# Decoder layer on one core: router logits taken ahead of the norm's gain and bias, and a reordered lead-in of the experts

## Chip, core and metric

The kernel runs on one core of a Trainium2 chip. The metric is the device time of one launch in microseconds (us). PE is the matmul engine, PEld its weight load, DVE the vector engine, ACT the scalar engine, POOL GpSimd; SP and the queues of ACT and POOL issue DMAs.

## What is computed

One decoder layer on 1024 tokens of width 1024, in float32: a token mixer (gated convolution, stick-breaking attention, chunked gated linear attention) with a common input and output projection, a residual layer norm, and a grouped top-2 mixture of 16 experts with a second residual layer norm. What matters here:

```python
mix = concat([y_conv, y_sb, y_gla]) @ w_out
x = layer_norm(ALPHA * x + mix, ln1_g, ln1_b)      # (x - mu) * rsqrt(var + eps) * g + b
scores = sigmoid(t @ router_w)                     # t = x, (1024, 1024) @ (1024, 16)
sel = scores + router_bias                         # best group of 4 experts by its two best, then top 2 in it
gate = one_hot(top_idx) * (top_w / sum(top_w))
for e in range(16):
    h = silu(t @ w1[e]) * (t @ w3[e])              # 1024 -> 512
    y = y + gate[:, e:e+1] * (h @ w2[e])           # 512 -> 1024
x = layer_norm(ALPHA * x + y, ln2_g, ln2_b)
```

## The kernel before

Every engine has its own hand-written program, and the orders within an engine are fixed by hand; engines wait for each other through counting semaphores. Large products are done in three matmuls from a high and a low part of each operand (`mm3`): ACT writes the high part, DVE subtracts to get the low one.

**Output projection and first norm.** A loop over 8 tiles of 128 tokens (`NT`), with two tiles more for what trails. PE does the 48 matmuls of tile i into two banks, DVE adds the residual (L1599), takes the statistics (`norm_stats`), ACT turns the variance into a reciprocal root by Ln and Exp (L1348, L1350), and DVE normalises (L1602), multiplies by `ln1_g` and adds `ln1_b` (both L1607). The semaphore `x1_ok` counts these three steps of each tile. SP then stores the tile to `x1_scratch` and `sum_scratch`. One or two tiles later PE transposes the finished tile (L941), ACT copies it to `x1T` (L1344), PE multiplies by the router weights `rw` into four groups of partitions (L977), ACT copies to `lgS` (L1329), and PE sums the four groups by a matmul with a 0/1 matrix `gsum` (`sum_groups`, L932). Short `spin` matmuls on zeros (L717) fill PE's waits.

**Router.** When all 8 tiles' logits are in `pa_`, ACT takes Exp of them (L1355), DVE makes the sigmoid by adding 1 and a reciprocal (L1639, L1640), ranks groups and experts in some 25 small operations, and PE counts tokens of each expert (L989 to L992). Every expert has 160 slots: 128 rows A and 32 spare rows B, which are spread as quarters of rows over 128 partitions. For the first three experts (`DIRECT`) the slots' token numbers don't come from the list in DRAM: DVE writes a one-hot matrix (`slot_hits`, L1675), PE multiplies it with the token numbers (`slot_tokens`, L1002, L1006), DVE turns these into row numbers (`slot_rows`, `firstA` and `firstB`). For all others DVE makes each token's two rows and gates (`row_gates`), and POOL scatters them to the list `slot_tokens` by 16 indirect DMAs (`scatter`, L579, 8 for each of a token's two choices).

**Expert blocks.** `pe_block(b)` does, in order: the products of the spare rows with w1 and w3 from unsplit weights (`spare_gu`, L1033), those of the rows A (`rows_gu` 0 and 1, 24 mm3 matmuls each), the transpose of `hB` (L1058), the transposes of the next expert's gathered rows (`x_transposes`, L1022, from `xgA` and `xgB`), the transposes of `hA` (L1063), the spare rows' second product (L1075) and the rows' second product. DVE and ACT split the 12 pieces of each expert's weights (`piece_hi` L1322, `piece_lo` L1624), the first four of an expert in the block ahead. In block 0 PE also does `slot_tokens(2)` between the two `rows_gu`, and DVE `slot_hits(2)` and `slot_rows(2)`.

**POOL's order.** Gather of expert 0 (`xgA`, then `xgB`, L596), 8 scatters, gather of expert 1, 8 scatters, gather of expert 2 (each gather after the transposes of the one before, since there is one `xgA` and one `xgB`), a wait for the scatters, then `pool_pass`: tables of experts 0 and 1 from the list (L605, L607), the quarter numbers (L613), gates and `add_rows(0)` (scale and scatter-add of the outputs, L636 to L646), tables 2 and 3, and only then `gather(3)` (L620, L621), `add_rows(1)`, and a loop of `step`. A step loads the table of expert b, sets the gates of b-2, gathers b, and adds the rows of b-2. An expert's outputs are in `yA`, `yB`; the blocks from 2 on write them only when all adds before have landed (`y_out`), and with gates from `slotG`.

Of the kernel before, what the change touches and what calls it, by code (L numbers as in the profile page):

```python
# [26 lines left out]
P = 128  # L27
# [104 lines left out]
def build(nc, I, out):  # L132
    ctx = ExitStack()
    with ctx:
# [86 lines left out]
        x1 = at("x1", 128 * K, [P, 2, D])  # L221
        x1T = at("x1T", 136 * K, [P, NK, P])
# [5 lines left out]
        def small(name, shape, dt=F32):  # L228
# [6 lines left out]
        rw = small("rw", [P, NK, TR])  # L235
        lgS = small("lgS", [P, P])
# [18 lines left out]
        slotG = small("slotG", [P, 2])  # L255
# [42 lines left out]
        xgA = rt("xgA", 6 * K, [P, D])  # L298
        xgB = rt("xgB", 10 * K, [P, DQ])
# [34 lines left out]
                  "x1t_ps x1t_ev lg_ps gsum_ok lgm_ps lg_ev rexp_ok route_step mask_ok pos_ps route_ok tokc_ok idb_ok skey_ok oneh_ok idxq_ok sids_ps sids_ok first_ok idl_z idl_st0 idl_st1 idx_in pool_go zrow_in xg_in slot_ok y_gated "  # L334
# [60 lines left out]
        def experts_of(eng, j, block):  # L395

            block(NE * j, True)
# [122 lines left out]
        def _(pool):  # L520
# [29 lines left out]
            for g in range(4):  # L550
                pool.wait_ge(S["gsum_ok"], 2 + g)
                pool.affine_select(gsum[:, :], gsum[:, :], [[-1, NE]], ALU.not_equal, 1.0, base=-TR * g, channel_multiplier=1)\
                    .then_inc(S["gsum_ok"], 1)
            pool.iota(zidl[:, :, 0], [[1, TW]], base=T, channel_multiplier=0).then_inc(S["tokc_ok"], 1)
# [26 lines left out]

            for s in range(2):
# [3 lines left out]
            for b in range(DIRECT):  # L586
                if b < 2:
                    pool.wait_ge(S["first_ok"], 2 * b + 2)
                if b:
                    scatter(b - 1)  # L590
                if b == 2:
                    pool.wait_ge(S["first_ok"], 2 * b + 2)
                if b:
                    pool.wait_ge(S["xtr_ps"], NXR * b)
                for buf, src, ids in ((xgA, x1_dram, firstA), (xgB, x1_quarters, firstB)):
                    pool.indirect_dma_start(buf[:, :], None, src, bass.IndirectOffsetOnAxis(ids[:, b:b + 1], 0)).then_inc(S["xg_in"], 16)  # L596
# [12 lines left out]
            def quarters(r, b, loaded=1):  # L609

                pool.wait_ge(S["idx_in"], 16 * (1 + NQ) * (b + loaded))
# [3 lines left out]
            def gather(r, b):  # L615

                pool.wait_ge(S["idxq_ok"], b + 1)
                pool.wait_ge(S["xtr_ps"], NXR * b)
                pool.sem_inc(S["pool_go"], 1)
                pool.indirect_dma_start(xgA[:, :], None, x1_dram, bass.IndirectOffsetOnAxis(tab[r][:, 0:1], 0)).then_inc(S["xg_in"], 16)  # L620
                pool.indirect_dma_start(xgB[:, :], None, x1_quarters, bass.IndirectOffsetOnAxis(tabQ[r][:, 0:1], 0)).then_inc(S["xg_in"], 16)  # L621

            def gates(r, b):

                pool.tensor_copy(slotG[:, :], tab[r][:, 1:4:2].bitcast(F32)).then_inc(S["slot_ok"], 1)

            def add_rows(r, b, buf=0):
# [7 lines left out]
                if first_block(b):  # L635
                    pool.tensor_scalar(yB[:, :], yB[:, :], slotG[:, 1:2], None, ALU.mult).then_inc(S["y_gated"], 1)  # L636
# [6 lines left out]
                if first_block(b):  # L643
                    pool.tensor_scalar(yA[:, :], yA[:, :], slotG[:, 0:1], None, ALU.mult).then_inc(S["y_gated"], 1)
# [11 lines left out]
            def pool_pass(j):  # L656
                b0 = NE * j
                load_table(0, b0)
                load_table(1, b0 + 1)
                quarters(0, b0, 2)  # L660
                quarters(1, b0 + 1)
                if not isinstance(j, int):
                    gather(0, b0)
                    gather(1, b0 + 1)
                gates(0, b0)
                if isinstance(j, int):
                    add_rows(0, b0)
                    gates(1, b0 + 1)
                load_table(2, b0 + 2)
                load_table(3, b0 + 3)  # L670
                quarters(2, b0 + 2, 2)
                quarters(3, b0 + 3)
                if not isinstance(j, int):
                    gather(2, b0 + 2)
                    add_rows(0, b0)
                    gates(1, b0 + 1)
                gather(3, b0 + 3)
                add_rows(1, b0 + 1, 1)
# [33 lines left out]
        def _(pe):  # L712
# [217 lines left out]
            def sum_groups(c):  # L930
                pe.wait_ge(S["lg_ev"], c + 1)
                pe.matmul(pa_[:, c * NE:(c + 1) * NE], lgS[:, :], gsum[:, :], start=True, stop=True).then_inc(S["lg_ps"], 1)  # L932

            for i in range(NT + 2):
                if i >= 2:
                    c = i - 2
                    pe.wait_ge(S["x1_ok"], 3 * c + 3)
                    if c >= 1:
                        pe.wait_ge(S["x1t_ev"], c)
                    for k in range(NK):  # L940
                        last = pe.transpose(pz[1][:, k * P:(k + 1) * P], x1[:, c % 2, k * P:(k + 1) * P], ident[:, :])  # L941
# [26 lines left out]
                if i >= 2:  # L968
                    c = i - 2
                    if c == 0:  # L970
                        pe.wait_ge(S["lnp_in"], 16 * 4)
                        pe.wait_ge(S["gsum_ok"], 6)
                        pe.wait_ge(S["o_ev"], NPR)
                    pe.wait_ge(S["x1t_ev"], c + 1)
                    for k in range(NK):
                        g = k % 4
                        last = pe.matmul(po[TR * g:TR * g + TR, 0:P], rw[:, k, :], x1T[:, k, :], start=(k < 4), stop=(k >= NK - 4),  # L977
# [7 lines left out]
            spin(34)  # L985
# [12 lines left out]
            def slot_tokens(b):  # L998
# [10 lines left out]
                if b:  # L1009
# [799 lines left out]
```

## Time and profile before

| what | value |
|---|---|
| median of 3 runs | 1015.3 us (1013.67 to 1017.0) |
| the profiled execution, its own time | 1015.48 us |
| its span in the trace | 1013.8 us |
| PE busy | 939.5 us (93%) |
| DVE busy | 607.0 us (60%) |
| ACT busy | 475.8 us (47%) |
| POOL busy | 201.5 us (20%) |
| share of PE in the chain that ended last | 78% |
| mean granted clock of PE | 0.968 |

The span is what the trace covers, the run's own time has some 1.7 us more around it. A timeline row gives the start of an operation in us from the span's start and its duration; a matmul's duration is longer than its distance to the next one, since they are pipelined, so distances between starts are the better measure on PE. "Idle before" names the wait that ended last.

### The profile page before, as it was taken

The numbers are of one execution on the slowest core, as the hardware profiler recorded it, in microseconds if no ns is written. First come the engines' busy times: TensorE is split into PE (matmuls) and PEld (weight loads), VectorE is DVE, ScalarE is ACT, GpSimd is POOL, SyncE is SP. The second block draws the span as 40 slices with busy tenths as digits, with TensorE's granted clock in tenths as the row PEclk, the third lists the DMA queues.
The fourth block names the chain that finished last, engine by engine and source line by source line (L and its number), as shares of the span: only waits on it lengthen the run. The fifth ranks groups of instructions, "written<-read, shape, count | busy, mean of one in ns | idle before, by whom it ended". The sixth has DMA issues, their size and how long they took to land.

```text
span 1013.8 us, 19150 instructions
## 1 busy us (share of the span) xinstructions
PE 939.5 (93%) x7424; PEld 759.2 (75%) x7424; DVE 607.0 (60%) x793; ACT 475.8 (47%) x758; POOL 201.5 (20%) x244
## 2 busy tenths in 40 slices
PE   9998989998999999979998899899999999999940
PEld 7777988995777777768886668688888888888820
DVE  3201733654564655676656946677777777777728
ACT  3312422224564564561113245666666666666614
POOL 2000000000000000020000276653333443332116
PEclk9999999998999999989999999999999999999975
DMA  9201021001010031049532189999999999999656
GB/s 258 59 21 42 21 63 42 1 2 42 22 42 22 22 74 42 1 143 378 192 127 85 32 193 327 281 327 319 329 321 311 314 321 316 310 320 317 196 144 257
DMA packets 102665, 168.18 MB, mean 166 GB/s; under 512 B 25776, under 2 KB 49328, under 8 KB 102608
## 3 DMA queue, kind: packets, MB, share of 16 engines
q1 hardware_dynamic: 88768, 145.05, 42.9%
q0 software_dynamic: 10800, 21.17, 8.9%
q10 hardware_dynamic: 3040, 1.19, 0.4%
q8 instruction: 37, 0.61, 0.3%
q14 instruction: 20, 0.16, 0.0%
HBM read 142.84 MB, written 24.54 MB: 165 GB/s over the span
## 4 chain that ended last, share of the span: by engine, by line
PE 78%; DVE 7%; DMA 4%; ACT 4%; POOL 4%; issue 2%; SPq 0%; POOLq 0%; ACTq 0%; DVEq 0%
PE bank L703 13%; PE bank L705 12%; PE bank L704 12%; PE pz L703 6%; PE pz L704 6%; PE pz L705 6%; PE pz L1033 5%; PE pz L876 3%; PE pz L1075 3%; PE bank L889 2%; PE bank L903 2%; POOL slot_tokens L579 1%; DMA tab<-slot_tokens 1%; PE bank L1022 1%; DVE cstat L1773 1%
## 5 line engine op out<-in xcount | busy, mean ns | idle before, releaser
L1624 DVE TENSOR_TENSOR el<-er,eh 128x1024 fp32r<-128x1024 f32 x192 | 225.2, 1221 | 53.6 <-ACT eh L1322 53.0
L1322 ACT ACTIVATE eh<-er 128x1024 fp32r<-128x1024 f32 x192 | 190.3, 1051 | 0.0
L1557 DVE TENSOR_TENSOR_SCAN Qs<-Qs 128x128 f32<-128x128 f32 (+7 forms) x48 | 65.0, 1355 | 78.4 <-ACT Qs L1237 78.4
L703 PE MATMUL bank<-xT_hi,w_hi 128*128 128x512 f32 (+1 forms) x264 | 106.6, 404 | 1.9 <-DVE xT_lo L1441 1.9
L705 PE MATMUL bank<-xT_hi,w_lo 128*128 128x512 f32 (+1 forms) x264 | 102.5, 388 | 0.0
L704 PE MATMUL bank<-xT_lo,w_hi 128*128 128x512 f32 (+1 forms) x264 | 102.3, 387 | 0.0
L703 PE MATMUL pz<-eh,xh 128*128 128x512 f32 x256 | 101.6, 397 | 0.0
L704 PE MATMUL pz<-el,xh 128*128 128x512 f32 x256 | 99.8, 390 | 0.0
L705 PE MATMUL pz<-eh,xl 128*128 128x512 f32 x256 | 99.7, 390 | 0.0
L548 POOL MEMSET rw<- 128x128 f32 x1 | 0.2, 204 | 434.1 <-ACT aT L1248 434.1
L703 PE MATMUL bank<-w_hi,xT_hi 128*128 128x384 f32 x192 | 65.8, 343 | 6.8 <-DVE w_lo L1429 5.5
L705 PE MATMUL bank<-w_hi,xT_lo 128*128 128x384 f32 x192 | 64.8, 337 | 0.0
L704 PE MATMUL bank<-w_lo,xT_hi 128*128 128x384 f32 x192 | 64.7, 337 | 0.0
L703 PEld LDWEIGHTS bank<-xT_hi,w_hi 128*128 128x128 f32 x264 | 50.5, 191 | 11.8 <-DVE xT_lo L1441 2.1
L1033 PE MATMUL pz<-er,xB 128*32 128x128 f32 x2048 | 59.2, 273 | 0.0
L1033 PEld LDWEIGHTS pz<-er,xB 128*32 128x32 f32 x2048 | 54.9, 110 | 5.5 <-issue 5.5
L705 PEld LDWEIGHTS bank<-xT_hi,w_lo 128*128 128x128 f32 x264 | 50.3, 190 | 10.6
L703 PEld LDWEIGHTS pz<-eh,xh 128*128 128x128 f32 x256 | 48.0, 188 | 12.8 <-issue 3.2
L704 PEld LDWEIGHTS bank<-xT_lo,w_hi 128*128 128x128 f32 x264 | 50.4, 191 | 8.8
L705 PEld LDWEIGHTS pz<-eh,xl 128*128 128x128 f32 x256 | 48.1, 188 | 10.2
L704 PEld LDWEIGHTS pz<-el,xh 128*128 128x128 f32 x256 | 48.1, 188 | 9.3
L703 PE MATMUL bank<-eh,hTh 128*128 128x512 f32 x128 | 51.7, 404 | 0.0
(274 smaller groups left out, 1831.3 us busy)
## 6 DMA issues: line engine op xcount, KB each, us to landing
er<-in_w_dram SPq DMA_DIRECT2D x192, 512.0 KB, 9.0
w_raw<-in_w_in_dram SPq DMA_DIRECT2D x21, 512.0 KB, 3.9
x_row<-in_x_dram SPq DMA_DIRECT2D x8, 512.0 KB, 9.0
xres<-in_x_dram SPq DMA_DIRECT2D x8, 512.0 KB, 5.8
x_scratch<-x SPq DMA_DIRECT2D x8, 512.0 KB, 2.8
sum_scratch<-x SPq DMA_DIRECT2D x8, 512.0 KB, 3.9
cx<-sum_scratch SPq DMA_DIRECT2D x8, 512.0 KB, 6.8
out_dram<-cx SPq DMA_DIRECT2D x8, 512.0 KB, 2.6
```

What stands on the lines that cost most here:

```text
L579: pool.indirect_dma_start(idl_dram, bass.IndirectOffsetOnAxis(rows_u[:, c, i:i + 1], 0), tokg[:, c, i, :], None, bounds_check=NROW - 1, oo ...
L703: pe.matmul(dst, lh, rh, start=(k == k_first), stop=False)
L704: pe.matmul(dst, lh, rl, start=False, stop=False)
L705: last = pe.matmul(dst, ll, rh, start=False, stop=(k == k_last))
L876: pe.matmul(pz[h][:, c:e], q[r, 0, own], q[r, 1, c:e], start=True, stop=(e < W), skip_group_check=True)
L889: last = pe.matmul(po[64 * h:64 * h + 64, 0:P], sv[:, j, (2 * p + h) * SB_D:(2 * p + h + 1) * SB_D], aT[:, h, j, :], start=(j == 0), stop= ...
L903: last = pe.transpose(tr_bank[g % 2][:, (j % 4) * P:(j % 4 + 1) * P], Bs[:, n % 2, h, j * P:(j + 1) * P], ident[:, :])
L1033: last = pe.matmul(guB[g * TR:(g + 1) * TR, m * P:(m + 1) * P], xB[:, k, :], er[:, p, h * 512 + g * P:h * 512 + (g + 1) * P], start=(k == ...
L1075: last = pe.matmul(yB_bank[g * TR:(g + 1) * TR, :], hTB[:, f, :], er[:, p, g * DQ:(g + 1) * DQ], start=(f == 0), stop=(f == NF - 1), skip_ ...
L1322: act.activation(eh[:, p, :], er[:, p, :], ACT.Copy).then_inc(S["eh_ok"], 1)
L1557: dve.tensor_tensor_scan(Qs[:, h, 0:W][:, ::-1], Qs[:, h, 0:W][:, ::-1], Qs[:, h, 0:W][:, ::-1], 1.0, ALU.mult, ALU.min).then_inc(S["scan_ ...
L1624: dve.tensor_tensor(el[:, p, :], er[:, p, :], eh[:, p, :].bitcast(F32), ALU.subtract).then_inc(S["el_ok"], 1)
```

## The change

1. **Logits from normalised rows.** L1602 writes (x - mu) * rstd to a buffer of its own, `xn`. PE transposes `xn` once that is written (`x1_ok` 3c+1 in place of 3c+3). The router's weights are multiplied by the gain on POOL (`rwg`), and the bias's share `ln1_b @ router_w` (`crow`, 16 numbers) comes from eight one-row matmuls at tile 2 and an ACT copy; `sum_groups` adds it to each tile by a matmul with a row of ones. Gain and bias come as columns by two more DMAs on ACT's queue, of 4-byte elements (`gbcol`).
2. **Last tile's gain and bias on POOL**, in place of DVE.
3. **ACT and DVE around the last tile.** Of the first expert's weights, pieces 0 and 1 are split while DVE takes the last tile's statistics, and 2 and 3 after the router's Exp (DVE: after the first rows' low parts) instead of all four ahead of the last `x1T`. Exp, add and reciprocal are done for seven tiles and then for the last one.
4. **Spins.** `spin(34)` after the logits is `spin(30)`; the one after `slot_tokens(2)` in block 0 is gone.
5. **DVE's slot order**: `slot_hits(0)`, pass count, `slot_rows(0)`, `slot_hits(1)`, `slot_rows(1)`.
6. **Gathers.** Two buffers `xgAs`, `xgBs` for experts 0 and 1, two for `slotG`. The spare rows are gathered first; block 0 does `spare_gu` before the transposes of its rows A. Expert 1 is gathered ahead of all scatters, expert 2 behind them.
7. **Lead-in.** `pool_pass` loads tables 3, 0, 1, does `gather(3)` at once, then the gates of 0 and 1, `add_rows(0)`, table 2, `add_rows(1)`.

```diff
-        slotG = small("slotG", [P, 2])
+        slotGs = [small(f"slotG{r}", [P, 2]) for r in range(2)]
+        xgAs = [rt("xgA0", 6 * K, [P, D]), rt("xgA1", 42 * K, [P, D])]
+        xgBs = [rt("xgB0", 10 * K, [P, DQ]), rt("xgB1", 50 * K, [P, DQ])]
...
+            pool.wait_ge(S["lnp_in"], 16 * 6)
+            pool.tensor_tensor(rwg[:, :, :], rw[:, :, :], gbcol[:, 0, :].unsqueeze(2).to_broadcast([P, NK, TR]), ALU.mult).then_inc(S["gsum_ok"], 1)
...
+            for a, op in ((0, ALU.mult), (1, ALU.add)):
+                pool.wait_ge(S["x1_ok"], 3 * NT - 2 + a)
+                src = (xn, x1)[a]
+                pool.tensor_tensor(x1[:, 1, :], src[:, 1, :], lnp[:, a, :], op).then_inc(S["x1_ok"], 1)
...
+            first_gather(0)
+            pool.wait_ge(S["xg_in"], 16)
+            pool.wait_ge(S["xa_in"], 16)
+            first_gather(1)
+            scatter(0)
+            scatter(1)
+            pool.wait_ge(S["xtr_ps"], NXR)
+            pool.wait_ge(S["xg_in"], 48)
+            first_gather(2)
...
+                if isinstance(j, int):
+                    for r in (3, 0, 1):
+                        load_table(r, b0 + r)
+                    for r in (3, 0, 1):
+                        quarters(r, b0 + r, b0 + 3)
+                    gather(3, b0 + 3, 0, b0 + 1)
+                    gates(0, b0)
+                    gates(1, b0 + 1, 1)
+                    add_rows(0, b0)
+                    load_table(2, b0 + 2)
+                    quarters(2, b0 + 2, b0 + 4)
+                    add_rows(1, b0 + 1, 1)
...
+                pe.matmul(at_c, ones1[:, :], crow[:, :], start=True, stop=False, skip_group_check=True)
+                pe.matmul(at_c, lgS[:, :], gsum[:, :], start=False, stop=True, skip_group_check=True).then_inc(S["lg_ps"], 1)
...
-                    pe.wait_ge(S["x1_ok"], 3 * c + 3)
+                    pe.wait_ge(S["x1_ok"], 3 * c + 1)
...
+                        for k in range(NK):
+                            last = pe.matmul(pa_[0:1, 256:256 + NE], gbcol[:, 1, k:k + 1], rw[:, k, 0:NE], start=(k == 0), stop=(k == NK - 1))
...
-            spin(34)
+            spin(30)
...
-                if b:
-                    spin(34)
...
+            spin(34)
...
                 spare_gu(b)
+                if first_block(b):
+                    x_transposes(b, (0, 1))
                 pe.wait_ge(S["xTl_ok"], 2 * b + 2)
...
+            for a, name in enumerate(("ln1_g", "ln1_b")):
+                act.dma_start(gbcol[:, a, :], I[name][0].rearrange("(k p) -> p k", p=P), allow_slow_non_contiguous=True).then_inc(S["lnp_in"], 16)
...
-                if i == NT + 1:
-                    act.wait_ge(S["ob_ps"], 2 * NT)
-                    for p in range(4):
-                        piece_hi(0, p)
...
+                    if i == NT - 1:
+                        act.wait_ge(S["ob_ps"], 2 * NT)
+                        piece_hi(0, 0)
+                        piece_hi(0, 1)
...
+            exps(0, NT - 1)
             groups_out(NT - 1)
+            exps(NT - 1, NT)
+            piece_hi(0, 2)
+            piece_hi(0, 3)
...
-                dve.tensor_scalar(x1[:, s, :], x1[:, s, :], bna[:, 0:1], rst[:, 1:2], ALU.subtract, ALU.mult).then_inc(S["x1_ok"], 1)
+                dve.tensor_scalar(xn[:, s, :], x1[:, s, :], bna[:, 0:1], rst[:, 1:2], ALU.subtract, ALU.mult).then_inc(S["x1_ok"], 1)
...
-            for b in range(2):
-                slot_hits(b)
-            for b in range(2):
-                slot_rows(b)
-
+            slot_hits(0)
             link(dve.tensor_reduce(rmax[:, :], rpos[:, NT, :], AX.X, ALU.max))
...
+            slot_rows(0)
+            slot_hits(1)
+            slot_rows(1)
...
                 x_lo(b0, ROUNDS_FIRST)
                 if isinstance(j, int):
+                    piece_lo(0, 2)
+                    piece_lo(0, 3)
                     slot_hits(2)
```

## Rows read from the trace of the kernel before

**Rows 1.** Page: the span line.

```profile
span 1013.8 us, 19150 instructions
```

**Rows 2.** Chain of waits, 500 to 760 us: start, us, what.

```profile
648.90 5.04 DMA xgB<-x_scratch,tabQ
...
663.26 3.63 PE pz L1033 x128
```

**Rows 3.** Timeline of PE, two blocks: start, us, operation [idle before<-releaser].

```profile
569.26 7.38 PE L717 MATMUL pz<-zb 128*128 128x384 bf16 x34
576.48 0.38 PE L1022 MATMUL pz<-ident,xgB 128*128 128x128 f32 x2
...
577.66 3.70 PE L1033 MATMUL pz<-er,xB 128*32 128x128 f32 x128
...
587.48 5.70 PE L717 MATMUL pz<-zb 128*128 128x384 bf16 x34
...
598.48 0.27 PE L1058 MATMUL pz<-ident,hB 128*128 128x128 f32 x1
600.69 1.74 PE L1022 MATMUL bank<-ident,xgA 128*128 128x128 f32 x8 [1.95 <-DMA xgB<-x_scratch,firstB]
...
611.52 3.70 PE L1033 MATMUL pz<-er,xB 128*32 128x128 f32 x128
...
626.16 0.27 PE L1058 MATMUL pz<-ident,hB 128*128 128x128 f32 x1
...
635.44 3.70 PE L1033 MATMUL pz<-er,xB 128*32 128x128 f32 x128
```

**Rows 4.** Windows: us, busy of PE PEld DVE ACT POOL, clock, DMA, GB/s.

```profile
571.80:572.60 0.80, 0.80 (x4) 0.44 (x3) 0.70 (x4) 0.00 (x0) 0.62 (x1) 0.50 0.87 118
```

**Rows 5.** Timeline of PE, a steady output-projection tile.

```profile
520.57 0.29 PE L932 MATMUL bank<-gsum,lgS 128*128 128x16 f32 x2
520.79 0.64 PE L977 MATMUL bank<-x1T,rw 128*32 128x128 f32 x16
```

**Rows 6.** Timeline of PE, after the last output-projection tile.

```profile
550.67 1.64 PE L717 MATMUL bank<-zb 128*128 128x384 bf16 x9
```

**Rows 7.** Timeline of DVE, last norm, router, slot rows.

```profile
549.85 2.48 DVE L1607 TENSOR_TENSOR x<-x,lnp 128x1024 f32<-128x1024 f32 x2
...
558.94 0.29 DVE L1641 TENSOR_TENSOR rv<-rs,rb 128x128 f32<-128x128 f32 x1
...
567.11 1.49 DVE L1675 TENSOR_TENSOR oneh<-slot,skey 128x1280 bf16<-128x1280 f32 x1
...
569.88 0.21 DVE L1691 TENSOR_SCALAR firstB<-sids,quad 128x1 uint32<-128x1 f32 x1
```

**Rows 8.** Timeline of ACT, same stretch.

```profile
550.98 3.89 ACT L1322 ACTIVATE eh<-er 128x1024 fp32r<-128x1024 f32 x4
```

**Rows 9.** Lines, last 29 us: shapes xcount | busy, mean ns | idle before.

```profile
L695 POOL TENSOR_TENSOR cx<-cx,lnq 128x1024 f32<-128x1024 f32 x7 | 16.4, 2353 | 15.7 <-ACT cx L1420 15.7
...
L1787 DVE TENSOR_TENSOR cx<-cx,lnq 128x1024 f32<-128x1024 f32 x1 | 1.9, 1896 | 1.4 <-ACT cx L1420 1.4
```

**Rows 10.** Timeline of DVE, expert blocks 0 and 1.

```profile
577.96 1.29 DVE L1630 TENSOR_TENSOR xl<-bank,xh 128x512 fp32r<-128x512 f32 x2 [0.48 <-ACT xh L1362]
...
583.24 4.62 DVE L1624 TENSOR_TENSOR el<-er,eh 128x1024 fp32r<-128x1024 f32 x4
...
622.49 2.36 DVE L1624 TENSOR_TENSOR el<-er,eh 128x1024 fp32r<-128x1024 f32 x2 [1.32 <-ACT eh L1322]
```

**Rows 11.** Timeline of POOL, lead-in of the experts.

```profile
609.68 0.59 POOL L605 DMA_DIRECT2D tab<-slot_tokens  x1 [1.87 <-DMA slot_tokens<-tokg,rows_u]
...
622.74 2.83 POOL L636 TENSOR_SCALAR yB<-yB,slotG 128x256 f32<-128x256 f32 x1 [0.24 <-POOL slotG L625]
```

**Rows 12.** DMA queues, window 7 to 8 us.

```profile
q10 hardware_dynamic: 402, 0.02, 30.1%
```

**Rows 13.** Timeline of DVE, output-projection tile 1.

```profile
468.72 1.22 DVE L1583 TENSOR_TENSOR mixl<-mix,mixh 128x1024 fp32r<-128x1024 f32 x1
```

More of the change, by code:

```diff
@@ L235, in build @@
         rw = small("rw", [P, NK, TR])
+        rwg = at("rwg", C0 + 1024, [P, NK, TR])
+        ones1 = at("ones1", C0 + 512, [1, P])
+        gbcol = small("gbcol", [P, 2, NK])
+        crow = small("crow", [1, NE])
         lgS = small("lgS", [P, P])
@@ L395, in experts_of @@
         def experts_of(eng, j, block):
-            block(NE * j, True)
+            block(NE * j, True, 0, 1)
             block(NE * j + 1, True, 1)
@@ L657, in pool_pass @@
                 b0 = NE * j
[L658 to L662, printed above, removed]
+                if isinstance(j, int):
[10 more added lines that the diff above has]
+                    add_rows(1, b0 + 1, 1)
+                else:
+                    for r in range(4):
+                        load_table(r, b0 + r)
+                    for r in range(4):
+                        quarters(r, b0 + r, b0 + 4)
                     gather(0, b0)
-                    gather(1, b0 + 1)
-                gates(0, b0)
-                if isinstance(j, int):
+                    gather(1, b0 + 1, 1)
+                    gather(2, b0 + 2)
+                    gates(0, b0)
                     add_rows(0, b0)
[L668 to L678, printed above, removed]
+                    gates(1, b0 + 1, 1)
+                    gather(3, b0 + 3)
+                    add_rows(1, b0 + 1, 1)
                 with pool.Fori(1, NE // 4) as i:
@@ L940, in _ @@
                     for k in range(NK):
-                        last = pe.transpose(pz[1][:, k * P:(k + 1) * P], x1[:, c % 2, k * P:(k + 1) * P], ident[:, :])
+                        last = pe.transpose(pz[1][:, k * P:(k + 1) * P], xn[:, c % 2, k * P:(k + 1) * P], ident[:, :])
                     last.then_inc(S["x1t_ps"], 1)
@@ L976, in _ @@
                         g = k % 4
-                        last = pe.matmul(po[TR * g:TR * g + TR, 0:P], rw[:, k, :], x1T[:, k, :], start=(k < 4), stop=(k >= NK - 4),
+                        last = pe.matmul(po[TR * g:TR * g + TR, 0:P], rwg[:, k, :], x1T[:, k, :], start=(k < 4), stop=(k >= NK - 4),
                                          skip_group_check=True)
@@ L1350, in _, with exps @@
                     act.activation(rst[:, 1:2], rst[:, 0:1], ACT.Exp, scale=-0.5).then_inc(S["lrs_ok"], 1)
+            def exps(t0, t1):
+                act.wait_ge(S["lg_ps"], t1)
+                act.activation(rs[:, t0:t1, :], pa_[:, t0 * NE:t1 * NE].rearrange("p (i e) -> p i e", e=NE), ACT.Exp, scale=-1.0)\
+                    .then_inc(S["rexp_ok"], 1)
+            exps(0, NT - 1)
             groups_out(NT - 1)
-            for p in range(4, AHEAD):
-                piece_hi(0, p)
-            act.wait_ge(S["lg_ps"], NT)
-            act.activation(rs[:, :, :], pa_[:, 0:NT * NE].rearrange("p (i e) -> p i e", e=NE), ACT.Exp, scale=-1.0).then_inc(S["rexp_ok"], 1)
+            exps(NT - 1, NT)
+            piece_hi(0, 2)
+            piece_hi(0, 3)
             def x_hi(b, rounds, order=ROUNDS):
@@ L1632, in _ @@
             dve.wait_ge(S["ob_ps"], 2 * NT)
-            for p in range(AHEAD):
-                piece_lo(0, p)
-            dve.wait_ge(S["rexp_ok"], 1)
+            piece_lo(0, 0)
+            piece_lo(0, 1)
             dve.wait_ge(S["tokc_ok"], 13 + NQ)
@@ L1638, in _ @@
             dve.tensor_copy(idb[:, :, :], idf[:, :, :]).then_inc(S["idb_ok"], 1)
-            link(dve.tensor_scalar(rs[:, :, :], rs[:, :, :], 1.0, None, ALU.add))
-            link(dve.reciprocal(rs[:, :, :], rs[:, :, :]))
+            for part, (t0, t1) in enumerate(((0, NT - 1), (NT - 1, NT))):
+                dve.wait_ge(S["rexp_ok"], part + 1)
+                link(dve.tensor_scalar(rs[:, t0:t1, :], rs[:, t0:t1, :], 1.0, None, ALU.add))
+                link(dve.reciprocal(rs[:, t0:t1, :], rs[:, t0:t1, :]))
             link(dve.tensor_tensor(rsel[:, :, :].rearrange("p (i g) j -> p i (g j)", g=NGRP), rs[:, :, :], bc(rb[:, :], NT), ALU.add))
```

90 lines of the change are left out of this document (48 added, 42 removed).

## The prediction

> **What bounds the kernel now.** I read the page first: PE is busy 93% and carries most of the chain of waits, so an edit pays where PE idles, spins or waits, and an operation taken off another engine pays only if PE or the router's chain waits for it. Then the chain of waits from 500 to 760 us, then the timelines of the engines from the last output-projection tile to the fourth expert. The reader should see three stretches that are not plain PE work. From the last projection matmul to the first expert there is a serial chain over ACT, PE and DVE: ACT splits four pieces of weights in 3.89 us from 550.98 [rows 8] and only then copies the last `x1T`, and DVE reaches the first router operation behind the sigmoid at 558.94 [rows 7]. Block 0 is long: `spare_gu` to `spare_gu` takes 611.52 - 577.66 = 33.86 us against 635.44 - 611.52 = 23.92 in block 1 [rows 3]. And block 2 takes 663.26 - 635.44 = 27.82 [rows 2, 3], 3.9 too much, with the gather of expert 3 issued only about 647 and landing 5 us after 648.90 [rows 2].
>
> **PE before the last tile: +1.6.** The matmul with the row of ones is one more like L932, which takes 520.79 - 520.57 = 0.22 us of PE's order [rows 5]. Tiles 3 to 7 each have one, while PE never idles there: 1.1. The eight one-row matmuls stand in the same stretch. The router's eight take 0.64 [rows 5]; I take 0.5. Bounds: 0.5 if the new ones cost a quarter, 2.9 if each of the eight costs 0.22 too. The `rwg` product and the two DMA issues have tiles 0 to 2 to hide in.
>
> **The chain from the last tile to the sigmoid: -1.3.** DVE's 2.48 us for gain and bias [rows 7] leave PE's way, but the transposes of the last tile gain little: the nine spins that begin at 550.67 end at 552.31 [rows 6], where DVE's two products ended too (552.33). What pays is ACT: with its pieces elsewhere the last `x1T` starts about 553.1, not behind 554.87 [rows 8]. PE's six spins and a sum stand in the way until 554.5, so the last logits come 1.3 earlier, and splitting Exp and reciprocal saves 0.9 more, 2.2 in all. Against it stands POOL's new work. A product of 1024 columns takes it 2.35 us [rows 9], two take 4.7. DVE's only product at the end of the kernel that ran beside such a one took 1896 ns [rows 9], against 1.22 for the same size [rows 13]; and POOL's scaling of 256 columns from 622.74 took 2.83 us, ending 0.7 after the two DVE products of 2.36 from 622.49 [rows 10, 11]. So each waits for the other. POOL will start behind DVE's pieces 0 and 1, about 552.2, and end about 557.3, where DVE wants to add the router bias at 556.7. I take off 0.9 and keep 1.3. Bounds: 2.2 with no conflict; below, 0.
>
> The Trainium skill (SBUF — State Buffer, Who interferes with whom) says that a DVE instruction with two SBUF inputs and a GpSimd one that reads SBUF exclude each other for the whole instruction; the trace agrees in the two places above. By the rule the gain would be 1.3, without it 2.2.
>
> **Slot rows and spin: +1.6, and the early gather is hidden.** The four small operations of the pass count and the five of `slot_rows(0)`, about 0.2 each (0.21 for one, and both `slot_rows` fit between 568.60 and 570.09) [rows 7], now precede `slot_hits(1)`, so `slot_tokens(1)` and the spin behind it come 1.6 later in the chain. In the trace of before the transposes of the spare rows start at 576.48, right behind the spin (569.26 + 7.38) [rows 3]: the spin, not the gather, set the start. So they start at 576.48 - 1.3 + 1.6 = 576.8, though their rows land some microseconds sooner. `spare_gu` no longer waits for eight other transposes, 0.3: it starts at 577.7, as before. The 34 spins took 7.38 us where 34 in block 0 took 587.48 to about 592.9, 5.4 [rows 3], because the clock was granted at half, 1.2 GHz of 2.4, in the middle of them [rows 4]. It had fallen behind a stretch of short waits and tiny matmuls; the change makes that stretch 1.6 longer, so I keep the slow spin. With the full clock the start would be 1.9 earlier.
>
> **Block 0: -4.7.**
> (a) The transposes of rows A now follow `spare_gu`, and the first matmul of `rows_gu` waits for them, for ACT and for DVE's two low parts. From the spare transposes to the first low part it took 577.96 - 576.48 = 1.5, less 0.2 for the spare ones, and both low parts take 1.29 [rows 3, 10]: +2.6.
> (b) `spin(34)` behind `slot_tokens(2)`: -5.4.
> (c) PE no longer waits for expert 1's rows (idle 1.95 before the transposes at 600.69, which then ran 1.74 for a usual 1) [rows 3]. From the end of `rows_gu` to the next `spare_gu` before: 611.52 - 598.48 = 13.0; in block 1: 635.44 - 626.16 = 9.3 [rows 3]. That would be -3.7, but DVE is now late. From its first low part it has 1.3 for both, ten pieces at 4.62/4 = 1.155, the one-hot of 1.5 + 0.2, `hB`, and `slot_rows(2)` with 0.7 before `hA`: 15.1, and `hA` is done at 15.8 [rows 7, 10]. PE ends `rows_gu` 1.3 + 11 + 0.6 = 12.9 after the same point (block 1: 626.16 - 615.2 = 11) and its next transposes at 14.1 [rows 3]. PE waits 1.7: -2.0 remain. Before, pieces 2 and 3 were split ahead and this work lay beside the spins.
> Sum 2.6 - 5.4 - 2.0 = -4.8, taken as -4.7 for semaphores. Bounds: -6.5 without the wait at `hA`, -3 if PE's two gaps also cost a half clock.
>
> **Lead-in: -3.9, +0.5.** `gather(3)` no longer stands behind POOL's scaling and adds. The tables start about where they did (609.68, first use at 622.74 [rows 11]), one more table included gives 624.5; PE has transposed expert 2's rows by 623, so the gather lands near 631, long before block 2 wants it at 645. The whole 3.9 of block 2 goes. Behind POOL's new wait are the gates of 0 and 1, then `add_rows(0)`, table 2, `add_rows(1)`, table 4, `gather(4)`. ACT waits for the gates of 1 in block 1 about 2.5 us, hidden by the pieces it still has in hand. `add_rows(1)` comes about 647.5 and lands by 656, where ACT wants to write block 2's outputs at 649 and needs to be free by 656: its slack is just used up. `gather(4)` lands at 663 to 669, wanted at 669. For both I put 0.5; bounds 0 and the 3.9 that this stretch loses now.
>
> **Sum.** 1.6 - 4.7 - 3.9 + 0.5 = -6.5, where the chain's -1.3 and the +1.6 behind it cancel with the 0.3. The span goes from 1013.8 [rows 1] to 1007.3. The run profiled took 1015.48, 0.2 above the median of 1015.3, so I forecast 1015.3 - 6.5 = 1008.8. What a measurement can tell from no change is about 0.3%, 3 us.
>
> **Rivals.**
> *The clock stays high and POOL does not disturb (0.15).* No half clock in the spin (-1.9), no conflict (-0.9): 1006.0. For it: the fall depends on where the waits lie. Against: they get longer.
> *The lead-in only moves (0.20).* `gather(3)` is early, but POOL's adds, now behind it, hold ACT's outputs in block 2, or `gather(4)` is late, and most of the 3.9 comes back there; or the gaps in block 0 halve the clock. Price 3 to 4: 1012.3. For it: the margin of 0 above. Against: a steady step leaves POOL several microseconds per block.
> *Slower by the 4-byte loads (0.09).* `gbcol` is 2048 elements of 4 bytes behind the norm's parameters. DVE at tile 0 waits for it before its gain, and the low part of tile 2 (468.72 to 469.94) [rows 13] is queued behind; PE wants it about 471. Small packets moved at 402 per us beside full loads at the start [rows 12], so 2048 take 5 us and land about 465, in time. If each small one had to let a 4 KB packet of the weights pass, they would land 10 to 15 us later, and PE would wait for all beyond 467.5. From 474 on the gain is gone; at 482 the time is 1023.
> *The change does what it says but a term is smaller (in the forecast's range).* The spare rows' early gather is this case already: it is counted at nothing.
>
> The Trainium skill (DMA: Bandwidth & Descriptors, Queues, rings and completion order) states that an engine alternates between queues by packets of several descriptors; by that the loads land in time, as the row on small packets suggests, and the slower rival falls away.
>
> **Numbers.** The forecast holds 0.56: 1006.5 to 1011. The range that leaves out no more than 2 in 10 is 1004.5 to 1013. Faster by over 0.3%: the forecast, the first rival and half of the second, 0.81; the same, its other half, 0.10; slower 0.09.
>
> **What would show it.** PE's last projection matmul 1.6 later; DVE's bias add 1.3 earlier than that shift alone gives, with one DVE product lengthened beside POOL's; spare transposes right behind a spin of 7 us; a PE gap of 1.5 us between `spare_gu` and `rows_gu` and one of 1.7 before the `hA` transposes; blocks 1, 2 and 3 at 23.9. A gap of PE at tile 2, or a block 2 or 3 above 25, would make it wrong.

## The result, and the profile after

The changed kernel takes 1019.86 us (median of 27 runs, 1016.69 to 1025.06) against 1015.57 (27 runs beside it): ratio 1.0044, 95% interval 1.0031 to 1.0057. It is slower by 0.44%, where 1008.8 was forecast. The profiled execution, span 1021.1, took 1022.84 us, 3.0 above the median; part of that is the loss below, whose size varies from run to run. The execution profiled before was near its own median, so the traces below differ by 7.3 us of span where the medians differ by 4.3.

Stage by stage, from the first projection matmul (which itself came 1.36 us later, at 449.00 for 447.64; in the thirteen traces of the changed kernel and its variants it lies anywhere from 447.12 to 452.28, so this is no effect that one trace can show). The stages end where DVE adds the residual behind the last projection matmul, where DVE adds the router bias, and at the starts of `spare_gu`. "Again" is a second profiled execution of the same changed kernel, span 1018.0:

| stage | before | after | difference | forecast | again |
|---|---|---|---|---|---|
| first projection matmul to DVE's residual add behind the last one | 98.41 | 107.04 | +8.63 | +1.6 | 103.22 |
| to DVE's bias add | 12.89 | 11.97 | -0.92 | -1.3 | 11.97 |
| to `spare_gu(0)` | 18.72 | 19.72 | +1.00 | +1.3 | 21.20 |
| block 0 | 33.86 | 28.99 | -4.87 | -4.7 | 31.35 |
| block 1 | 23.92 | 23.94 | 0 | 0 | 23.93 |
| block 2 | 27.76 | 23.93 | -3.83 | -3.9 | 23.92 |
| block 3 | 23.94 | 29.95 | +6.01 | +0.5 | 28.63 |

Two stages hold nearly the whole miss: the projection tiles, and block 3.

**The projection tiles.** ACT's timeline with its DMA issues (ACTq), from the last of the loads of parameters to the mixer's high part of tile 1, before and then in the changed kernel:

```profile
455.21 0.60 ACTq L1314 DMA_DIRECT2D rb<-in_router_bias_dram  x1
455.86 1.06 ACT L1305 ACTIVATE mixh<-mix 128x1024 fp32r<-128x1024 f32 x1 [0.78 <-ACT mix L1255]
```
```profile
456.96 0.60 ACTq L1350 DMA_DIRECT2D gbcol<-in_ln_g_dram  x1
457.60 3.79 ACTq L1350 DMA_DIRECT2D gbcol<-in_ln_b_dram  x1
461.42 2.11 ACTq L1351 DMA_DIRECT2D rb<-in_router_bias_dram  x1
463.58 1.06 ACT L1340 ACTIVATE mixh<-mix 128x1024 fp32r<-128x1024 f32 x1 [6.75 <-issue]
```

The issue of a DMA is an instruction of ACT's own program. The first load of 1024 elements of 4 bytes went out in 0.60 us, the second took 3.79, and the small `rb` behind it 2.11 where it took 0.60 before. Only then comes the high part of tile 1. DVE and PE follow. The rows below are the first matmul of tile 1 in PE's timeline, and DVE's gain at tile 0, which waits for all six loads:

```profile
465.94 0.50 PE L727 MATMUL pz<-wo_hi,mixh 128*128 128x512 f32 x1 [4.18 <-DVE mixl L1630]
...
473.75 1.23 DVE L1654 TENSOR_TENSOR x<-xn,lnp 128x1024 f32<-128x1024 f32 x1 [3.58 <-DMA rb<-in_router_bias_dram]
```

PE, which has no wait at tile 1 before, stands 4.18. DVE's wait costs PE nothing here: PE has no wait at tile 2. The table of windows of PE (busy, granted clock, DMA share, GB/s) shows a second price behind PE's wait, half clock:

```profile
462.00:466.00 4.00, 0.06 (x1) 1.00 1.01 374
466.00:468.00 2.00, 2.00 (x6) 0.67 1.10 353
468.00:470.00 2.00, 2.00 (x6) 0.50 1.11 346
470.00:472.00 2.00, 2.00 (x10) 0.98 1.09 359
```

At 1.2 GHz of 2.4 from about 466.7 to 470 PE loses another 1.7 (its twelve matmuls to 470.39 take 4.45, and 2.73 at the usual 0.2275 each). The matmul with the row of ones is the third part (the rows of before are in [rows 5]):

```profile
516.45 0.39 PE L959 MATMUL bank<-crow,ones 1*128 1x16 f32 x2
516.77 0.40 PE L960 MATMUL bank<-gsum,lgS 128*128 128x16 f32 x2
517.10 0.64 PE L1008 MATMUL bank<-x1T,rwg 128*32 128x128 f32 x16
```

It moves the next by 0.32, L960 now takes 0.33 of the order, not 0.22, and the projection matmul ahead takes 0.32 for 0.23; L1008 comes every 13.16 us, against 12.64 before. That is 0.52 a tile.

**The chain behind the last tile.** DVE, then POOL, in the changed kernel (compare [rows 7, 8]):

```profile
556.04 0.69 DVE L1646 SCALAR_TENSOR_TENSOR x<-xres,pz 128x512 f32<-128x512 f32 x1 [4.65 <-PE pz L729]
559.71 4.52 DVE L1671 TENSOR_TENSOR el<-er,eh 128x1024 fp32r<-128x1024 f32 x2
564.15 2.32 DVE L1684 CAST idb<-idf 128x16 bf16<-128x16 f32 x1
568.01 0.29 DVE L1689 TENSOR_TENSOR rv<-rs,rb 128x128 f32<-128x128 f32 x1
```
```profile
559.96 3.19 POOL L594 TENSOR_TENSOR x<-xn,lnp 128x1024 f32<-128x1024 f32 x1 [81.25 <-DVE xn L1649]
563.22 3.21 POOL L594 TENSOR_TENSOR x<-x,lnp 128x1024 f32<-128x1024 f32 x1
```

Three DVE instructions, 6.8 us where they need 2.5, and two of POOL, 3.2 each where 2.35 were expected: each engine held the other. The ends interleave as if they took turns: POOL's first ends at 563.15, DVE's second piece 1.1 later at 564.23, POOL's second product at 566.43, and the cast at 566.47.

**The experts.** PE's starts (compare [rows 3]):

```profile
579.93 7.05 PE L741 MATMUL pz<-zb 128*128 128x384 bf16 x34
586.82 0.38 PE L1055 MATMUL pz<-ident,xgB 128*128 128x128 f32 x2
587.73 3.70 PE L1066 MATMUL pz<-er,xB 128*32 128x128 f32 x128 [0.53 <-ACT xB L1409]
594.03 0.50 PE L727 MATMUL pz<-eh,xh 128*128 128x512 f32 x1 [1.57 <-DVE xl L1677]
608.36 0.66 PE L1098 MATMUL pz<-ident,hA 128*128 128x128 f32 x4 [1.37 <-DVE hA L1788]
616.72 3.70 PE L1066 MATMUL pz<-er,xB 128*32 128x128 f32 x128
664.59 3.70 PE L1066 MATMUL pz<-er,xB 128*32 128x128 f32 x128
671.75 0.50 PE L727 MATMUL pz<-eh,xh 128*128 128x512 f32 x1 [1.88 <-DVE el L1671]
684.59 0.66 PE L1098 MATMUL pz<-ident,hA 128*128 128x128 f32 x4 [2.00 <-DVE hA L1788]
685.59 3.36 PE L1110 MATMUL pz<-er,hTB 128*32 128x256 f32 x32
694.54 3.70 PE L1066 MATMUL pz<-er,xB 128*32 128x128 f32 x128
```

Block 0 is what was forecast, gap for gap. Block 3 has two waits, 3.9 together, and a stretch at half clock (L1110 takes 3.36 for 1.93). POOL's timeline, then ACT's, shows why:

```profile
640.29 4.15 POOL L664 TENSOR_SCALAR yA<-yA,slotG 128x1024 f32<-128x1024 f32 x1
644.72 2.34 POOL L666 DMA_INDIRECT sum_scratch<-yA,tab  x1 [0.28 <-POOL yA L664]
646.47 1.25 POOL L624 DMA_DIRECT2D tab<-slot_tokens  x1
656.39 0.26 POOL L632 TENSOR_SCALAR tabQ<-tab,quad 128x1 uint32<-128x1 uint32 x1 [6.62 <-DMA tab<-slot_tokens]
659.18 1.58 POOL L666 DMA_INDIRECT sum_scratch<-yA,tab  x1 [0.30 <-issue]
671.60 1.08 POOL L640 DMA_INDIRECT xgA<-x_scratch,tab  x1 [1.01 <-POOL tabQ L632]
```
```profile
669.02 0.48 ACT L1436 ACTIVATE yB<-pz,slotG 128x256 f32<-128x256 f32 x1 [9.77 <-DMA sum_scratch<-yA,tab]
```

The adds of expert 1, issued at 659.18, land 9.8 us later. ACT stands for them, in front of block 2's outputs, from 659.25, and splits expert 3's weights late; PE's 1.88 is a wait for DVE's low part of such a piece.

### The profile page after: what moved, and what is told of

Its sections match the earlier page's. It is cut to its first block, busy times and chain, and to the rows that moved or that the text cites. A ratio compares the mean times of both kernels' runs of the same rounds, so it can differ in the third digit from the quotient of the medians.

```text
span 1021.1 us, 19160 instructions
## 1 busy us (share of the span) xinstructions
PE 940.4 (92%) x7418; PEld 759.1 (74%) x7418; DVE 609.5 (60%) x793; ACT 475.8 (47%) x760; POOL 218.1 (21%) x248
## 4 chain that ended last, share of the span: by engine, by line
PE 74%; DVE 8%; DMA 6%; POOL 4%; ACT 4%; issue 3%; ACTq 1%; SPq 0%; POOLq 0%; DVEq 0%
PE bank L727 12%; PE bank L729 12%; PE bank L728 12%; PE pz L727 6%; PE pz L729 6%; PE pz L728 6%; PE pz L1066 4%; PE pz L900 3%; PE pz L1110 3%; PE bank L913 2%; PE bank L927 2%; DMA sum_scratch<-yA,tab 2%; POOL slot_tokens L588 1%; DMA tab<-slot_tokens 1%; DVE el L1671 1%
## 5 line engine op out<-in xcount | busy, mean ns | idle before, releaser
L1671 DVE TENSOR_TENSOR el<-er,eh 128x1024 fp32r<-128x1024 f32 x192 | 227.8, 1236 | 59.6 <-ACT eh L1359 59.0
```

The source lines that it names most:

```text
L1671: dve.tensor_tensor(el[:, p, :], er[:, p, :], eh[:, p, :].bitcast(F32), ALU.subtract).then_inc(S["el_ok"], 1)
```

## The experiments

All are edits of the changed kernel; ratios are to the kernel before, timed beside each. Differences between two ratios are sure to about 0.002 (0.004 for experiments 10 and 11, with 8 and 6 runs). Each has one trace, so a stage of one trace against another shows a cause by its waits; its size holds for that execution.

**1. The loads behind the high part of tile 1, on a semaphore of their own.**

```diff
-            for a, name in enumerate(("ln1_g", "ln1_b")):
-                act.dma_start(gbcol[:, a, :], ...).then_inc(S["lnp_in"], 16)
...
                     mix_hi(i + 1)
+                if i == 0:
+                    for a, name in enumerate(("ln1_g", "ln1_b")):
+                        act.dma_start(gbcol[:, a, :], ...).then_inc(S["gb_in"], 16)
...
-                    dve.wait_ge(S["lnp_in"], 16 * 6)
+                    dve.wait_ge(S["lnp_in"], 16 * 4)
```

> The two loads of gain and bias as columns are issued on ACT's queue behind the mixer's high part of tile 1, not ahead of it, and count on a semaphore of their own, so that DVE's gain at tile 0 doesn't wait for them. Theory (it is the issue on ACT's queue, 4.4 us, that makes PE late at tile 1): in the trace the high part of tile 1 starts at about 459, PE has no wait of 4 us at tiles 0 to 2, the first operation behind the last projection matmul comes about 4 us earlier than in the changed kernel, and the time is 4 us (0.4%) lower: ratio to the kernel before 1.000, 0.998 to 1.002. Rival (the late landing holds something that wants the gain itself, POOL's scaled weights or PE's one-row matmuls): the loads now land later still, so PE waits at tile 2 instead and the ratio stays at 1.004 or goes above.

Measured: 0.9998 (0.9982 to 1.0015). ACT's timeline:

```profile
459.22 1.06 ACT L1342 ACTIVATE mixh<-mix 128x1024 fp32r<-128x1024 f32 x1 [0.78 <-ACT mix L1292]
```

No wait of PE at tiles 1 or 2, projection stage 100.79 in place of 107.04 (103.22 in the second execution). The theory holds, and the change without this loss is no gain either.

**2. The same move, the shared semaphore kept** (DVE's gain waits for all six).

> As the run with the loads moved behind the high part of tile 1, but on the shared semaphore: DVE's gain at tile 0 still waits for all six loads of parameters, now issued about 2 us later. Issue theory: the landing costs nothing as long as DVE ends the low part of tile 2 before PE wants it, which would need a landing before 474; with the loads issued from about 460 and 14 us to land, they land at about 474 to 476, DVE waits 5 us or more, and 0 to 3 us of the 4 us won by the move are lost again: ratio 1.000 to 1.003. Landing theory (what the slower rival of the prediction said): the whole loss is due to DVE's wait, so the ratio here is that of the changed kernel or more, 1.004 to 1.007, and the own semaphore, not the move, is what wins.

Measured: 1.0056 (1.0036 to 1.0075), projection stage 107.52. DVE's timeline, PE's, and PE's windows:

```profile
472.57 1.23 DVE L1655 TENSOR_TENSOR x<-xn,lnp 128x1024 f32<-128x1024 f32 x1 [4.99 <-DMA gbcol<-in_ln_b_dram]
```
```profile
476.54 0.80 PE L727 MATMUL bank<-wo_hi,mixh 128*128 128x512 f32 x1 [3.47 <-DVE mixl L1631]
```
```profile
476.00:478.00 2.00, 1.46 (x4) 0.50 1.03 410
478.00:480.00 2.00, 2.00 (x6) 0.50 1.03 410
480.00:482.00 2.00, 2.00 (x6) 0.50 1.02 416
```

The issue no longer holds tile 1, and all of it is lost at tile 2 for the landing, 14.9 us after the issue at 457.72: 3.5 of wait and 2.9 of half clock. The landing alone costs as much as the changed kernel loses here or more (107.52 against 107.04 and 103.22), though there PE waits only for the issue: the first wait hid the second. Here the landing theory was the right one. The fourth case, an early issue on a semaphore of its own, was not run; that the issue alone costs PE its wait at tile 1 rests on the traces of the changed kernel.

**3. One bias matmul over all 8 tiles.**

```diff
                 if c == 0:
                     pe.wait_ge(S["cr_ok"], 1)
+                    pe.matmul(pa_[:, 0:NT * NE], ones1[:, :], crow...to_broadcast([1, NT, NE]), start=True, stop=False, ...)
...
-                pe.matmul(at_c, ones1[:, :], crow[:, :], start=True, stop=False, skip_group_check=True)
```

> The bias's share of the logits is added by one matmul with a row of ones over all 8 tiles (128 columns) ahead of the first tile's sum, in place of one in each tile. Theory (each such matmul costs PE's order 0.4 us, against the 0.22 that was forecast): from one tile's sum of groups to the next 12.7 us in place of 13.2, and the time 2 to 3 us lower than the changed kernel: ratio 1.002. Rival (the tiles' period is longer for another reason, such as the normalised rows' transposes or a clock): period stays at 13.1 and the ratio at 1.004.

Measured: 1.0013 (0.9998 to 1.0028); L1009 now comes every 12.66 us. The theory holds: 0.5 a tile. Less than that is won: the one matmul has its own price, and with PE's wait at tile 1 taken off, the projection stage is 99.88 against 101.21 in the second execution of the changed kernel, 1.3 less. The ratio fell by about 3 us, with an uncertainty of 2.

**4. Block 2's outputs freed.** ACT and DVE wait for the adds of expert 0 only, whose buffers they write; each of POOL's adds waits for the one before.

```diff
-                        act.wait_ge(S["y_out"], 32 * b)
+                        act.wait_ge(S["y_out"], 32 * (b - early))      # early = 1 in block 2; DVE the same
```

> ACT and DVE write block 2's outputs when the adds of expert 0 have landed, and don't wait for those of expert 1, which use the other buffers; POOL's add of each expert keeps the order of the adds in DRAM. Theory (block 3 is 6 us too long because ACT stands before block 2's outputs for the landing of expert 1's add): block 3 goes from 29.95 to about 24, no stretch at half clock in it, and the time is 4 to 6 us lower: ratio 0.998 to 1.000. Rival (gather of expert 4 or the tables behind the adds are late as well): block 3 or block 4 keeps 3 us or more of it, ratio 1.002 or above.

Measured: 1.0043 (1.0023 to 1.0062), block 3 at 30.39. The rival was right. In PE's timeline the wait is now for the rows of expert 4:

```profile
680.11 1.97 PE L1056 MATMUL bank<-ident,xgA 128*128 128x128 f32 x8 [3.70 <-DMA xgB<-x_scratch,tabQ]
```

Table 4 and the gather of expert 4 stand behind the same adds. The gather is issued 86.2 us after `spare_gu(0)`, 83.9 in the changed kernel.

**5. POOL's order as well.** Table 2 is loaded behind the first three, table 4 ahead of the adds of expert 1.

```diff
+                    load_table(2, b0 + 2, "idx2_in")
...
                     add_rows(0, b0)
-                    load_table(2, b0 + 2)
-                    quarters(2, b0 + 2, b0 + 4)
+                    load_table(0, b0 + 4)
                     add_rows(1, b0 + 1, 1)
```

> As the run that frees block 2's outputs, and besides POOL loads table 2 right behind the first three (it lands while POOL waits for these) and table 4 ahead of the adds of expert 1, not behind them. Theory (block 3 has two causes of the same size: ACT held by the adds of expert 1, and the gather of expert 4 behind them, which landed 3.7 us late once the first was gone): gather of expert 4 issued 3 us earlier, no PE wait on it, block 3 at 24 in place of 30, and the ratio 0.004 to 0.006 below the changed kernel's: 0.998 to 1.000. Rival (POOL's chain of scale, add, landing, table, gather is what it is, and the wait comes back in block 4): blocks 3 and 4 together above 51 us, ratio 1.002 or more.

Measured: 1.0006 (0.9990 to 1.0021), blocks 1 to 4 at 23.93 to 23.95. POOL's timeline:

```profile
653.35 0.63 POOL L625 DMA_DIRECT2D tab<-slot_tokens  x1 [8.93 <-DMA sum_scratch<-yA,tab]
661.36 1.05 POOL L641 DMA_INDIRECT xgA<-x_scratch,tab  x1 [0.87 <-POOL tabQ L633]
```

The gather is issued 9.5 us earlier than in experiment 4 (10.5 counted from `spare_gu(0)`), not 3. Block 3 had two causes, each worth the whole 6 us while the other stands behind it, and with both gone it takes 23.93. POOL's order alone was not run; ACT would then still wait for the adds of expert 1, which are issued 72.7 us after `spare_gu(0)` here and 71.5 in the changed kernel. Of the 6 us, 2.3 came back behind the last block (`spare_gu(4)` to the end 328.9 in place of 326.6): 1.3 between ACT's last output and the issue of the last add (2.10 for 0.76), and 1.1 behind the start of POOL's last product (7.79 for 6.73). Why is open.

**6. The old lead-in order (part 7 undone).**

> Part 7 alone is undone: tables 0 and 1, gates and adds of expert 0, tables 2 and 3, then the gather of expert 3 and the adds of expert 1. Theory (part 7 moved a wait of 3.9 us from block 2 into one of 6 us in block 3): block 2 at about 28, block 3 at 24, and the ratio 0.002 below the changed kernel's, 1.002. Rival (with the gathers of 0 to 2 now behind or ahead of the scatters, the old order would be later than it was, and the new one is a gain): block 2 above 30 and the ratio at 1.004 or more.

Measured: 1.0039 (1.0022 to 1.0056), block 2 at 31.40, block 3 at 23.93. PE's timeline:

```profile
658.14 1.97 PE L1057 MATMUL bank<-ident,xgA 128*128 128x128 f32 x8 [4.52 <-DMA xgB<-x_scratch,tabQ]
```

The rival was right in the trace, while the two ratios can't be told apart: `spare_gu(1)` to `spare_gu(4)` is 79.27, against 77.82 with part 7 and 75.62 before. POOL's first table load stands at `spare_gu(1)` + 0.8 here and + 4.6 in the changed kernel, where it was at -1.8 before: PE won 4.9 in block 0, POOL's chain of scatters did not, and so part 7 had more to mend than it shows. In the second execution of the changed kernel that stretch is 76.48.

**7. Part 1 undone.**

> Part 1 of the change alone is undone: PE transposes the scaled rows again, no scaled weights on POOL, no bias matmuls, no one-row matmuls, no loads of gain and bias as columns; all other parts stay. Theory (part 1 costs about 4.5 us by its loads and 3 us by its matmuls, and gives back 1 to 2 us at the last tile): no PE wait of over 1 us at tiles 0 to 2, spare_gu of expert 0 some 5 to 7 us earlier from the first projection matmul than in the changed kernel's 138.7, ratio to the kernel before 0.998 to 1.000. Rival (the ratio of the changed kernel comes from the experts' lead-in alone): ratio stays at 1.003 to 1.005.

Measured: 1.0008 (0.9991 to 1.0025). `spare_gu(0)` comes 134.66 after the first projection matmul, 4.1 earlier than in the changed kernel, where 5 to 7 were expected. The projection stage is 98.54, as before; so part 1 is the whole of its loss. But the stage to the bias add takes 16.48, since PE now waits for POOL's two products on the last tile:

```profile
560.03 1.91 PE L963 MATMUL pz<-ident,x 128*128 128x128 f32 x8 [4.17 <-POOL x L591]
```

**8. The last tile's gain and bias on DVE again (part 2 undone).**

> The last tile's gain and bias are taken on DVE again (2.5 us) instead of POOL. Theory (POOL's two products and DVE's work on SBUF hold each other, so POOL's help is worth less than 1 us): ratio within 0.002 of the changed kernel, 1.003 to 1.006, and DVE's piece and product beside it at their usual 1.2 us, not 4.5 for two. Rival (POOL's help is worth its whole 2.5 us): ratio 1.007.

Measured: 1.0015 (0.9998 to 1.0032). From the residual add to the bias add 11.26 us, against 11.97 with POOL's help. The help costs 0.7. DVE's timeline:

```profile
565.34 2.35 DVE L1667 TENSOR_TENSOR el<-er,eh 128x1024 fp32r<-128x1024 f32 x2
567.61 0.17 DVE L1680 CAST idb<-idf 128x16 bf16<-128x16 f32 x1
```

The ratio came out 0.003 below the changed kernel's, below what either theory gave; the trace explains 0.7 us of that, and the rest is not explained. The profiled execution was the slowest of the 12, with PE's wait at tile 1 at 7.21 us.

**9. DVE's work of block 0 in another order.**

```diff
-                x_lo(b0, ROUNDS_FIRST)
                 if isinstance(j, int):
                     piece_lo(0, 2)
                     piece_lo(0, 3)
                     slot_hits(2)
+                x_lo(b0, ROUNDS_FIRST)
```

> In block 0 DVE splits pieces 2 and 3 and makes the one-hot of expert 2 ahead of the low part of the first rows, not behind it; it has 3 us of idle time there before PE's transposes of the rows A. Theory (the wait of 1.4 us before the transposes of hA is DVE's work queued in the wrong place): that wait is gone, the 1.57 before the first matmul of rows_gu stays or grows by under 0.5, block 0 at 27.6 in place of 29.0; but the gain is lost again in block 3, which waits for POOL's chain and that does not start earlier: spare_gu of expert 4 as in the changed kernel, ratio 1.003 to 1.005. Rival (block 3 is not tied to POOL's absolute time): 1.4 us less in the end, ratio 1.002.

Measured: 1.0022 (1.0006 to 1.0038). Block 0 at 27.35, the wait ahead of `hA` gone. Block 3 still takes 29.00, but not more: `spare_gu(0)` to `spare_gu(4)` takes 104.24 against 106.81, so the theory that block 3 takes the gain back is not borne out. How much of the 1.6 is kept can't be told: the same stretch varies between 104.9 and 107.8 among the traces that leave it alone.

**10. All mends** (experiments 1, 3, 5 and 9).

> All mends together: loads of the columns behind the high part of tile 1 on a semaphore of their own, one bias matmul over all tiles, block 2's outputs freed, POOL's new table order, DVE's work of block 0 in the new order. Theory (the causes are separate places on the path and add up: 4 for the loads, 2 for the matmuls, 1.4 in block 0, 5 in block 3): 1007 to 1008 against 1015.7, ratio 0.992, 0.990 to 0.995. Rival (a faster PE runs into POOL's chain, whose times don't move with it): a wait of 1 to 3 us for the gather of expert 3 or 4 returns, ratio 0.995 to 0.998.

Measured: 1010.0 us, 0.9936 (0.9910 to 0.9961). Projection stage 99.42, block 0 27.37, blocks 1 to 3 at 23.93 to 23.95, no wait for a gather: the theory holds. The 2.3 us behind the last block are lost here too (328.9).

**11. All mends, the last tile on DVE.**

> As the run with all mends, and the last tile's gain and bias on DVE again. Theory (POOL's help costs 0.7 us in the chain from the last projection matmul to the bias add, 11.97 against 11.26 in the run with DVE alone): 0.7 us less than all mends, that is within 0.001 of its ratio or just below. Rival (the run with DVE alone was faster by 0.3% for this reason): 2 to 3 us less than all mends, ratio 0.989.

Measured: 1008.92 us, 0.9932 (0.9906 to 0.9958), not to be told from 10 by time. In the trace the stage to the bias add is 10.50 against 11.97. This version is 0.7% faster than the kernel before and 1.1% faster than the changed one timed beside it (1019.77). That it meets the forecast of 1008.8 is chance: block 0 takes 6.5 less than before where 4.7 were forecast, and 2.4 are lost behind the last block, where nothing was.

**12. The changed kernel again.**

> The changed kernel once more, unaltered, beside the last three: ratio 1.003 to 1.006 as before. If PE's wait at tile 1 varies from run to run with the time that the issues of the columns take (2.3 to 7.2 us in the traces so far), it will be another one than the 4.18 of its first trace, and from a wait above 3 us on the clock stands at half for 2 us or more behind it; if the wait is fixed it is 4.2 again.

Measured: 1.0030 (1.0011 to 1.0050), PE's wait at tile 1 2.01 us. In the traces of the eight executions with the same program in this stretch it is 1.93, 2.01, 2.27, 2.37, 2.69, 3.30, 4.18 and 7.21, following the issues of `ln_b` and `rb` behind it; the clock stood at half behind the last three and behind none of the others. Why the issues take so different times in one program is open. The first profile, with 4.18, shows this loss too large: the median wait is 2.5, and the projection stage some 5 us longer, not 8.6.

## Why the prediction was wrong

**The step that failed first** is "the `rwg` product and the two DMA issues have tiles 0 to 2 to hide in". The product had (PE never waited for it). The issues are not beside ACT's work but in its program, one place ahead of the high part of tile 1, for which PE is the next in line: 6.5 us of issues in one piece where 0.60 stood before, 2 to 7 us of PE's wait. I had costed the number of instructions and not how long one with 1024 elements holds its engine.

**The slower rival** named the right loads and the right threshold, and a price of its own: landing. In the changed kernel it was hidden behind the issue; experiment 2 shows it alone, landing by 472.57 and costing 3.5, and 2.9 more by half clock, which it had not counted. Its own price at that point was 4 (472.5 less 467.5, less the 1 us by which that execution ran later). Its chance, 0.09, rested on a rate of 402 packets per us at the start, under which the loads would land at 465. Here 14.9 us passed from issue to use. The Trainium skill (DMA: Bandwidth & Descriptors, Queues, rings and completion order) says that an engine takes a packet of several descriptors from one queue before it turns to the next; the prediction took from it that the loads land in time. In experiment 2 they did not, so that reading fails; in what portions the engines alternated no run here shows.

**PE before the last tile, +1.6:** a term mis-sized. Experiment 1, free of both waits, has 100.79 - 98.41 = 2.4; a tile's ones matmul costs 0.52 and not 0.22, since the matmuls around it slow too. The count was off the other way: only four of them, those of the loop's tiles 3 to 6, stand ahead of the last residual add, not five, so 2.1, and some 0.4 for the eight one-row matmuls.

**The chain, -1.3:** measured -0.9, the mechanism right in direction and underrated. The two engines held each other as the rows of before showed; but I took the help for a gain with a discount, and it was a loss of 0.7 (experiment 8), 1.5 beside one bias matmul (11 against 10). The gain came from the rest, part 1 and the new order of ACT: 1.6 without the help (12.89 to 11.26, experiment 8). Which of the two gave it no run shows. By the rule of the Trainium skill (SBUF — State Buffer, Who interferes with whom) each waits for the other's whole instruction; the trace agrees, 4.52 for 2.35 on DVE, 3.2 for 2.35 on POOL.

**Slot rows and spin, +1.3:** right, +1.0; half clock and 7.05 us of spins. In the second execution the 34 spins took 8.54, PE waited 2.72 for the first low part, not 1.57, and the clock fell again in block 0, which then took 31.35: the two stages together are 52.55 there and 48.71 in the first. That is 3.8 us between two executions of one kernel, more than I gave the clock.

**Block 0, -4.7:** right, -4.87, with the two waits forecast at 1.5 and 1.7 found at 1.57 and 1.37.

**Lead-in, -3.9 and +0.5:** the first right; the second is the other failed step, "its slack is just used up". The mechanism is that of the second rival. The adds were taken to land 8.5 us after issue and took 9.8, and the last of them was issued 1.6 us later, counted from `spare_gu(0)`, than forecast; so ACT, which had to be free by 656 in the prediction's times, was free 3.0 us too late, and what I priced at 0.5 cost 6.0. With no slack the term stood or fell by errors of that size, and the stall of ACT came back on PE with a half clock: 1.88 + 2.00 of waits and about 1.7 of clock. Experiments 4 and 5 show the gather of expert 4, which I had named as the other half, at the same price behind it. The second rival had a chance of 0.20 and a time of 1012.3; its mechanism came true beside the loss by the loads, and its price of 3 to 4 was too low.

Together, at the profile: 8.63 - 0.92 + 1.00 - 4.87 - 3.83 + 6.01 = +6.0, and 1.36 ahead of all: 7.3, with nothing behind, the difference of the spans (1021.1 - 1013.8).

## What to carry to other kernels

A DMA issue takes its place in its engine's order, and here one with a thousand small elements held it for microseconds, which vary: look at what stands behind it in the same program before saying that it has time. Where two waits end close to each other, removing the later one shows the other: cost each with the other gone. A stage that is shortened does not shorten the chains of other engines beside it (here POOL's scatters, tables and adds); write down which of their steps has slack after the shift, and price a slack of zero as a stall.

## What the runs showed of the hardware

- Two loads of 1024 elements of 4 bytes from ACT's queue, in the twelve traces that have them: the first issued in 0.56 to 0.60 us, the second in 2.58 to 4.49, and where a small load stood behind them that one in 0.60 to 4.22. The first landed 6.2 to 13.6 us after its issue, the second 13.2 to 15.9, beside weight loads (345 to 405 GB/s in all from 463 us to the landing, in the changed kernel).
- After a PE wait of 3.3 us or more at tile 1 or 2 the granted clock stood at half (1.2 GHz) for 3 to 6 us; after one of 2.7 or less it stayed whole at tile 1. The length of the wait does not decide alone: at tile 0 PE waits 2.71 in every trace, that of before too, and there 2 to 3 us of half clock follow (0.50 from 448 to 450 before).
- A scatter-add of 128 rows of 1024 numbers, that of expert 1, landed 9.1 to 10.9 us after its issue in the traces with the new lead-in.
- A cast of 16 columns on DVE took 2.32 us beside POOL's product, and 0.17 without it.
